# Streaming 1 MB weight blocks as 4 KB pieces from two 512 KB halves, in a hybrid decoder layer on 8 cores

## The chip, the cores and the metric

The kernel runs on all 8 cores of one Trainium2 chip. Cores 0 to 3 are one die, cores 4 to 7 the other. The metric is the device time in microseconds (us) of the slowest core, as the median of several executions. Every core executes the same program on its own share of the tokens, and no core waits for another.

## The reference

One decoder layer is computed on x of 512 tokens by 2048 channels, in float32.

```python
mod = jax.nn.silu(c) @ w_ada[layer] + b_ada[layer]
sh1, sc1, g1, sh2, sc2, g2 = [m[:, None, :] for m in jnp.split(mod, 6, axis=-1)]
u = x * (1.0 + sc1) + sh1
y = token_mixer(u, positions, w_in[layer], w_gla_gate[layer], b_gla_gate[layer],
                gla_norm_g[layer], w_out[layer])
x = layer_norm(DEEPNORM_ALPHA * x + (1.0 + g1) * y, ln1_g[layer], ln1_b[layer])
u = x * (1.0 + sc2) + sh2
y = conv_ffn(u, w_up[layer], conv_w[layer], conv_b[layer], w_down[layer])
x = layer_norm(DEEPNORM_ALPHA * x + (1.0 + g2) * y, ln2_g[layer], ln2_b[layer])
```

The token mixer is one input projection, a gated linear attention group (4 heads), a dilated window attention group (8 heads) and one output projection. The feed-forward part projects 2048 channels up to 2 x 5632, runs a causal convolution of width 3 over the tokens, gates, and projects down. `w_ada` is 2048 x 12288, the projections together are somewhat larger. All the weights are float32.

## The kernel before, in words

Each core owns 64 tokens (and 2 before them), and computes their outputs with all weights of the layer. So each core reads every weight once: about 317 MB, in blocks of mostly 1 MB.

**The blocks.** The host lays the weights out ahead (function `kernel`, lines 1490 to 1590). `w_stream` has 189 blocks, `w_ada_t` has 96, each of 128 partitions (P) by 2048 float32 (SLOT, 8 KB). In memory a block is one contiguous megabyte, the 8 KB row of partition 0, then that of partition 1, and so on. A block of `w_stream` holds two halves of work of 1024 columns (HALF): columns 0 to 1023 of each row are one half, the others the next. `w_first` has 8 blocks of 7296-byte rows.

**The order.** A plan written out ahead (`make_plan`) gives one list of steps that all engines follow. `stream_blocks` reads the order of the loads off it. SyncE's queue (SP, lines 525 to 556) issues one DMA for each block in that order into a ring of buffers: 5 slots of 1 MB (`ring`) up to the feed-forward part, and 8 (with `more`, 3 further slots) in it. Before a load SP waits (L541 and around) until the block that was in the slot has been used up; `freed` gives the semaphore: `w_lo` for weights and `ada_dot` for `w_ada_t`. The last block of all is loaded as two DMAs of 512 KB, one for each half (L547, L548). The DMAs of SP's queue are q1 in the profile. ScalarE issues a few small ones (q10).

**The use of a block.** A weight block is split into a high and a low part, a half (128 x 1024) at a time: ScalarE copies the raw half into a rounded one (`wH`, L593), VectorE subtracts (`wL`, L850), and that frees the raw slot. TensorE then multiplies high and low parts by high and low parts (L1155). A block of `w_ada_t` is multiplied by silu(c) and summed along its row by VectorE in one instruction (L858), which frees the slot. Both read the slot through the same addresses in SBUF, whatever order the bytes came in: partition p, columns 0 to 2047.

Of the kernel before, what the change touches and what calls it, by code (L numbers as in the profile page):

```python
# [29 lines left out]
P = 128  # L30
D = 2048
T = 512
KT = D // P
# [17 lines left out]
SLOT = 2048  # L51
HALF = SLOT // 2
# [256 lines left out]
def ring_slots():  # L309

    late = [(FFN_BLOCK + i) % RING for i in range(RING)] + list(range(RING, RING + MORE))
    slots, before, count, last, seen = [], [], [], {}, {}
    for n in range(len(RING_BLOCKS)):
        s = n % RING if n < FFN_BLOCK else late[(n - FFN_BLOCK) % (RING + MORE)]
        slots.append(s)
        before.append(last.get(s))
        seen[s] = seen.get(s, 0) + 1
        count.append(seen[s])
        last[s] = n
    return slots, before, count  # L320


SLOTS, BEFORE, SLOT_COUNT = ring_slots()
# [19 lines left out]
def build(nc, x_t, x_nat, c_in, pos_rows, w_first, w_stream, w_ada_t, w_gate, vec, tok_rows, span_win,  # L343
# [3 lines left out]
    def sb(name, shape, dt, at=None):  # L347
        size = int(np.prod(shape[1:])) * 4
        if at is None:
            at = used[0]  # L350
            used[0] += (size + 31) // 32 * 32
        assert at + size <= nc.sbuf_usable_end, (name, at + size - nc.sbuf_usable_end)
        return nc.alloc_sbuf_tensor_at(name, shape, dt, offset=at)

    ring = [sb(f"ring{s}", [P, SLOT], F32) for s in range(RING)]
# [108 lines left out]
    S = {n: nc.alloc_semaphore(n) for n in names}  # L464
    x_in = [nc.alloc_semaphore(f"x{s}_in") for s in range(X_RING)]
    landed = [nc.alloc_semaphore(f"ring{s}_in") for s in range(RING + MORE)]
# [4 lines left out]
    def bank(b, rows=P, cols=T):  # L471
        return ps[0:rows, b, 0:cols]

    def block_source(item):
        what, i = item
        if what == "ada":
            return w_ada_t[i], SLOT
        if i < KT // 2:
            return w_first[i], 2 * FIRST_W
        return w_stream[i - KT // 2], SLOT  # L480

    def freed(item):

        what, i = item
        if what == "ada":
            return S["ada_dot"], ADA_RANK[i] + 1
        return low_ready(2 * i + 1)
# [35 lines left out]
    with nc.Block() as block:  # L523

        @block.sync
        def _(sp):

            sp.dma_start(c_row[0:1, :], c_in).then_inc(S["c_in"], 16)
            sp.dma_start(vecs[:], vec).then_inc(S["const_in"], 16)
            for item in BLOCKS:  # L530
                if item[0] == "x":
                    k = item[1]
                    if k >= X_RING:
                        sp.wait_ge(S["uf_ready"], k - X_RING + 1)
                    sp.dma_start(xk[:, k % X_RING, :], x_t[:, k, :]).then_inc(x_in[k % X_RING], 16)
                    continue
                n = BLOCK_AT[item]
                if BEFORE[n] is not None:
                    sp.wait_ge(*freed(RING_BLOCKS[BEFORE[n]]))
                elif SLOTS[n] >= RING:  # L540
                    sp.wait_ge(S["y_step"], 8)  # L541
                source, size = block_source(item)
                if n < len(RING_BLOCKS) - 1:
                    sp.dma_start(ring[SLOTS[n]][:, 0:size], source).then_inc(landed[SLOTS[n]], 16)
                else:

                    sp.dma_start(ring[SLOTS[n]][:, 0:HALF], source[:, 0:HALF]).then_inc(landed[SLOTS[n]], 16)  # L547
                    sp.dma_start(ring[SLOTS[n]][:, HALF:SLOT], source[:, HALF:SLOT]).then_inc(S["last_in"], 16)  # L548

            for c in range(2):  # L550
                cols = slice(c * T, (c + 1) * T)
                sp.wait_ge(S["fin_ready"], c + 1)
                sp.dma_start(out[:, cols], outf[:, cols]).then_inc(S["out_done"], 16)
            sp.wait_ge(S["out_done"], 32)
# [1042 lines left out]
```

## Time and profile before

| | us |
|---|---|
| median of 3 executions, slowest core | 975.34 |
| lowest and highest of the 3 | 974.73, 976.87 |
| span of the profiled execution, slowest core (core 3) | 964.0 |
| spans of the 8 cores in it | 958.9 to 964.0 |
| VectorE busy in it | 846.9 |
| TensorE busy in it | 837.7 |

The profile shows one execution on the slowest core; its span goes from the first to the last instruction. No device time of the profiled execution by itself is listed. The median of the three timed ones lies 11.3 us above the span. The profile gives, for each DMA queue, the packets, the bytes, and the time that the packets took as a share of 16 DMA engines' time. Here one packet is one contiguous piece of a transfer, or the 4 bytes of a semaphore.

### The profile page before, as it was taken

The page shows a single profiled execution, that of the slowest core. Times are in us where ns is not written, and L with a number is a line of the kernel's source. Part 1 is how long each engine was busy: PE and PEld are TensorE (multiplying, and loading weights), DVE is VectorE, ACT ScalarE, POOL GpSimd, SP SyncE. Part 2 cuts the span into 40 slices and gives each one's busy share as a digit, 9 for nine tenths or more (in the row PEclk, how much of TensorE's full clock was granted, in tenths as well). Part 3 has the DMA queues.
Part 4 walks back from the last instruction along what each step waited for, and adds up shares of the span by engine and source line. Part 5 has one row for each costly group of instructions (what it writes and reads, how often), then busy time and mean ns, then how long its engine had stood idle before and what let it go on. Part 6 is the DMA issues. An engine that isn't in the chain of part 4 may idle for free.

```text
span 964.0 us, 10749 instructions; the slowest of 8 cores (958.9 to 964.0 us)
## 1 busy us (share of the span) xinstructions
PE 837.7 (87%) x3834; PEld 550.7 (57%) x3834; DVE 846.9 (88%) x1086; ACT 578.0 (60%) x828; POOL 11.3 (1%) x7
## 2 busy tenths in 40 slices
PE   2767868997898889979999799998987999989986
PEld 1545546784465467968875456554544555545553
DVE  7887888789999999988889889987989988878987
ACT  1311213545444554747676599786776877978873
POOL 0000000000000000000000000000004000000000
PEclk9998999998999999999999889999998999999998
DMA  8999999998999999999999999999999999999993
GB/s 274 329 332 328 343 339 342 341 336 293 335 343 346 318 343 332 330 343 342 329 335 343 344 325 338 344 336 324 346 349 331 339 348 346 330 348 345 341 335 127
DMA packets 46777, 317.88 MB, mean 330 GB/s; under 512 B 5283, under 2 KB 5605, under 8 KB 9856
## 3 DMA queue, kind: packets, MB, share of 16 engines
q1 hardware_dynamic: 45074, 311.32, 95.0%
q10 hardware_dynamic: 1651, 5.89, 2.1%
q8 instruction: 30, 0.49, 0.2%
q14 instruction: 22, 0.18, 0.1%
HBM read 316.40 MB, written 0.52 MB: 329 GB/s over the span
## 4 chain that ended last, share of the span: by engine, by line
DMA 45%; DVE 35%; PE 11%; ACT 5%; issue 4%; DVEq 0%; SPq 0%; ACTq 0%
DMA ring<-w_stream 19%; DMA more<-w_stream 15%; DVE wL L850 14%; PE ps L1155 11%; DMA ring<-w_ada_t 9%; DVE ring L858 8%; DVE wLmore L850 4%; ACT wH L593 3%; DMA ring<-w_first 1%; DVE zL L1034 1%; ACT u2f L795 1%; DVE kA L953 1%; DVE wsum L1000 0%; DMA vecs<-vec 0%; DVE tmp L949 0%
## 5 line engine op out<-in xcount | busy, mean ns | idle before, releaser
L850 DVE TENSOR_TENSOR wL<-ring,wH 128x1024 fp32r<-128x1024 f32 (+1 forms) x230 | 268.3, 1210 | 53.7 <-ACT wH L593 53.2
L593 ACT ACTIVATE wH<-ring 128x1024 fp32r<-128x1024 f32 (+1 forms) x230 | 230.7, 1044 | 110.2 <-DMA ring<-w_stream 98.0
L858 DVE CUSTOM_DVE_ANT_0 ring<-ring,csil 128x2048 f32<-128x2048 f32 x96 | 218.4, 2285 | 15.0 <-DMA ring<-w_ada_t 14.7
L1155 PE MATMUL ps<-uH,wH 128*128 128x512 f32 x208 | 89.1, 429 | 49.4 <-DVE uL L905 29.3
L850 DVE TENSOR_TENSOR wLmore<-ring,wHmore 128x1024 fp32r<-128x1024 f32 x68 | 85.2, 1299 | 7.9 <-ACT wHmore L593 7.7
L1155 PE MATMUL ps<-uL,wH 128*128 128x512 f32 x208 | 87.3, 420 | 0.0
L1155 PE MATMUL ps<-uH,wL 128*128 128x512 f32 x208 | 87.3, 420 | 0.0
L850 DVE TENSOR_TENSOR wLmore<-more,wHmore 128x1024 fp32r<-128x1024 f32 x64 | 75.1, 1217 | 6.7 <-ACT wHmore L593 6.7
L1155 PEld LDWEIGHTS ps<-uH,wH 128*128 128x128 f32 x208 | 41.0, 197 | 68.5 <-issue 35.0
L596 ACT ACTIVATE uH<-tmp,mod 128x512 fp32r<-128x512 f32 x16 | 11.6, 723 | 112.9 <-DVE tmp L900 112.9
L593 ACT ACTIVATE wHmore<-ring 128x1024 fp32r<-128x1024 f32 x68 | 68.5, 1058 | 15.3 <-DMA ring<-w_stream 14.2
L1155 PE MATMUL ps<-wHmore,u2H 128*66 128x512 f32 x176 | 72.1, 410 | 5.3 <-DVE wLmore L850 5.3
L1155 PE MATMUL ps<-wHmore,u2L 128*66 128x512 f32 x176 | 71.6, 407 | 0.0
L593 ACT ACTIVATE wHmore<-more 128x1024 fp32r<-128x1024 f32 x64 | 64.0, 1051 | 12.2 <-DMA more<-w_stream 12.0
L1155 PE MATMUL ps<-wH,u2H 128*66 128x512 f32 x176 | 70.0, 398 | 1.3 <-DVE wL L850 1.3
L1155 PE MATMUL ps<-wLmore,u2H 128*66 128x512 f32 x176 | 71.1, 404 | 0.0
L1155 PE MATMUL ps<-wH,u2L 128*66 128x512 f32 x176 | 70.4, 400 | 0.0
L1155 PE MATMUL ps<-wL,u2H 128*66 128x512 f32 x176 | 70.1, 398 | 0.0
L1155 PE MATMUL ps<-PT,xn 128*128 128x264 f32 x256 | 62.6, 393 | 0.3 <-ACT zt L707 0.3
L1155 PEld LDWEIGHTS ps<-PT,xn 128*128 128x128 f32 x256 | 48.1, 194 | 9.4 <-issue 1.6
L1155 PE MATMUL ps<-wH,zH 128*66 128x128 f32 (+1 forms) x192 | 47.1, 270 | 5.8 <-DVE wL L850 4.8
L1155 PEld LDWEIGHTS ps<-uH,wL 128*128 128x128 f32 x208 | 41.2, 198 | 11.3
(218 smaller groups left out, 1481.2 us busy)
## 6 DMA issues: line engine op xcount, KB each, us to landing
ring<-w_stream SPq DMA_DIRECT2D x140, 1024.0 KB, 15.8
ring<-w_ada_t SPq DMA_DIRECT2D x96, 1024.0 KB, 12.4
more<-w_stream SPq DMA_DIRECT2D x48, 1024.0 KB, 20.7
ring<-w_first SPq DMA_DIRECT2D x8, 912.0 KB, 13.6
xk<-x_t SPq DMA_DIRECT2D x16, 256.0 KB, 14.1
xn<-x_nat ACTq DMA_DIRECT2D x4, 1024.0 KB, 11.5
ring<-w_stream SPq DMA_DIRECT2D x2, 512.0 KB, 19.7
out<-outf SPq DMA_DIRECT2D x2, 256.0 KB, 2.1
```

Of the source, the lines that this page charges most:

```text
L593: A_(split_half(i)[0][:, 0:size], raw, ACT.Copy).then_inc(S["w_hi"], 1)
L596: A_(uH[:, i, :], tmp4[:, i % 2, :], ACT.Identity, bias=mod[:, SHIFT1 + i:SHIFT1 + i + 1])\
L795: A_(u2f[:, k, :], ps[:, UT_BANK[c % 2], f * Q:(f + 1) * Q], ACT.Identity, scale=lnA[:, 0, k:k + 1], bias=lnA[:, 1, k:k + 1]).then_inc(S[" ...
L850: V.tensor_tensor(lo[:, 0:size], raw, hi[:, 0:size].bitcast(F32), ALU.subtract)\
L858: V.tensor_tensor_reduce(out=slot[:], in0=slot[:], in1=csil[:], scale=1.0, scalar=0.0, op0=ALU.mult, op1=ALU.add, accum_out=mod[:, i:i + 1])\
L953: V.tensor_tensor(kA[:, i, :], t1, t2, ALU.add).then_inc(S["rot_step"], 1)
L1034: V.tensor_tensor(zL[:, k, :], zt[:, (i - 1) % 3, :], zH[:, k, :].bitcast(F32), ALU.subtract)\
L1155: return nc.tensor.matmul(out_, lhsT, rhs, start=first, stop=last, skip_group_check=True)
```

## The change

The host lays each block of `w_stream` and `w_ada_t` out as two contiguous halves of 512 KB: the 4 KB of columns 0 to 1023 of partitions 0 to 127, then those of columns 1024 to 2047. The load of a block stays one DMA of 1 MB into the same slot, with three-dimensional patterns on both sides: for each partition, 4 KB from the first half and 4 KB from the second, 512 KB apart. In SBUF every byte lands where it did. The two DMAs of the last block each read one contiguous half. `w_first` and every other load stay as they were.

```diff
+    def sides(halves):
+
+        return halves.rearrange("h p f -> p h f")
+
     def block_source(item):
         what, i = item
         if what == "ada":
-            return w_ada_t[i], SLOT
+            return sides(w_ada_t[i]), SLOT
         if i < KT // 2:
             return w_first[i], 2 * FIRST_W
-        return w_stream[i - KT // 2], SLOT
+        return sides(w_stream[i - KT // 2]), SLOT
...
                 if n < len(RING_BLOCKS) - 1:
-                    sp.dma_start(ring[SLOTS[n]][:, 0:size], source).then_inc(landed[SLOTS[n]], 16)
+                    to = ring[SLOTS[n]][:, 0:size]
+                    if size == SLOT:
+                        to = to.rearrange("p (h f) -> p h f", h=2)
+                    sp.dma_start(to, source).then_inc(landed[SLOTS[n]], 16)
                 else:
 
-                    sp.dma_start(ring[SLOTS[n]][:, 0:HALF], source[:, 0:HALF]).then_inc(landed[SLOTS[n]], 16)
-                    sp.dma_start(ring[SLOTS[n]][:, HALF:SLOT], source[:, HALF:SLOT]).then_inc(S["last_in"], 16)
+                    sp.dma_start(ring[SLOTS[n]][:, 0:HALF], source[:, 0, :]).then_inc(landed[SLOTS[n]], 16)
+                    sp.dma_start(ring[SLOTS[n]][:, HALF:SLOT], source[:, 1, :]).then_inc(S["last_in"], 16)
...
+    def by_half(blocks):
+
+        return np.ascontiguousarray(blocks.reshape(-1, P, 2, HALF).transpose(0, 2, 1, 3))
+
...
-    w_stream = w_stream.reshape(-1, P, SLOT)
-
-    w_ada_t = np.ascontiguousarray(w_ada[0].T).reshape(6 * KT, P, D)
+    w_stream = by_half(w_stream.reshape(-1, P, SLOT))
+
+    w_ada_t = by_half(w_ada[0].T.reshape(6 * KT, P, D))
```

## Rows read from the trace of the kernel before

**Rows 1.** The page: busy time of each engine, share of the span, instructions.

```profile
PE 837.7 (87%) x3834; PEld 550.7 (57%) x3834; DVE 846.9 (88%) x1086; ACT 578.0 (60%) x828; POOL 11.3 (1%) x7
```

**Rows 2.** The page: the DMA engines in 40 slices, packets in all, and SP's queue.

```profile
DMA  8999999998999999999999999999999999999993
...
DMA packets 46777, 317.88 MB, mean 330 GB/s; under 512 B 5283, under 2 KB 5605, under 8 KB 9856
...
q1 hardware_dynamic: 45074, 311.32, 95.0%
```

**Rows 3.** Busy time by stretches: PE, PEld, DVE, ACT, POOL, clock, DMA share, GB/s.

```profile
170.00:230.00 60.00, 58.41 (x236) 44.42 (x235) 50.77 (x49) 32.49 (x36) 0.00 (x0) 0.97 0.95 325
...
345.00:400.00 55.00, 52.60 (x267) 43.08 (x266) 54.08 (x87) 33.37 (x70) 0.00 (x0) 0.97 0.97 333
...
600.00:720.00 120.00, 111.54 (x466) 63.17 (x465) 104.34 (x142) 93.44 (x123) 0.00 (x0) 0.99 1.00 339
...
760.00:910.00 150.00, 141.74 (x602) 83.24 (x603) 130.31 (x176) 121.78 (x174) 0.00 (x0) 0.99 1.00 344
```

**Rows 4.** The chain of waits, 760 to 835 us: start, duration, what.

```profile
785.27 21.23 DMA more<-w_stream
...
806.53 1.07 ACT wH L593
...
807.62 2.38 DVE wL L850 x2
...
810.02 21.95 DMA more<-w_stream
```

**Rows 5.** Waits of SP's own queue: total us, times, longest.

```profile
SPq L544 <- DVE wL L850: 366.5, 126, 12.1
SPq L544 <- DVE mod L858: 261.5, 96, 8.8
SPq L544 <- DVE wLmore L850: 176.2, 61, 9.0
```

**Rows 6.** DMA issues: count, size of each, median us from issue to landing.

```profile
ring<-w_stream SPq DMA_DIRECT2D x140, 1024.0 KB, 15.8
ring<-w_ada_t SPq DMA_DIRECT2D x96, 1024.0 KB, 12.4
more<-w_stream SPq DMA_DIRECT2D x48, 1024.0 KB, 20.7
```

**Rows 7.** SP's issues into the ring: duration in ns, min/median/max.

```profile
L544 SPq DMA_DIRECT2D ring<-w_stream x140: 327/328/555, 138.6 to 925.7; - x140
L548 SPq DMA_DIRECT2D ring<-w_stream x1: 643/643/643, 928.8 to 928.8; - x1
```

**Rows 8.** DMA, 600 to 720 us: packets, and SP's queue.

```profile
DMA packets 5585, 40.70 MB, mean 339 GB/s; under 512 B 620, under 2 KB 620, under 8 KB 620
...
q1 hardware_dynamic: 5580, 40.63, 99.8%
```

**Rows 9.** One of the fastest single microseconds, columns as in rows 3.

```profile
222.75:223.75 1.00, 1.00 (x6) 0.81 (x5) 1.00 (x2) 0.02 (x1) 0.00 (x0) 1.00 1.02 426
```

**Rows 10.** DMA of core 0, 954 to 960 us: the output alone, 2 KB pieces.

```profile
DMA packets 288, 0.52 MB, mean 87 GB/s; under 512 B 32, under 2 KB 32, under 8 KB 288
...
q1 hardware_dynamic: 288, 0.52, 23.4%
```

**Rows 11.** DMA of core 3, 942 to 950 us: the end of the weights.

```profile
DMA packets 401, 1.82 MB, mean 227 GB/s; under 512 B 51, under 2 KB 51, under 8 KB 307
...
q1 hardware_dynamic: 401, 1.82, 60.1%
```

**Rows 12.** The same of core 4.

```profile
DMA packets 253, 0.93 MB, mean 116 GB/s; under 512 B 34, under 2 KB 34, under 8 KB 245
...
q1 hardware_dynamic: 253, 0.93, 36.4%
```

**Rows 13.** DMA of core 3, 0 to 5 us: ScalarE's queue, 2 KB pieces.

```profile
q10 hardware_dynamic: 195, 0.36, 37.8%
```

## The prediction

> **What bounds the kernel now.** I read the busy times first, then the DMA line, then the chain, and priced single pieces last. VectorE and TensorE are busy for 88% and 87% of the span [rows 1], which alone would leave open what bounds it. The DMA engines are busy in nine tenths or more of 37 of the 40 slices [rows 2]. In the stages shown their share is 0.95 to 1.00 until 910 us, and 1.00 through the feed-forward part, where VectorE is at 87% (104.34 of 120 and 130.31 of 150 us) [rows 3]. The reader should see in the chain how these two facts go together: VectorE frees a slot at 785.27 us, the load issued then lands 21.23 us later, ScalarE and VectorE take 3.45 us for that block and free the slot again [rows 4]. A cycle of 24.75 us (785.27 to 810.02) for 8 slots is 8.39 MB, 339 GB/s, the rate of rows 3. The load doesn't take 21 us by itself. It stands behind six others, and the stream of bytes sets when it lands. So a block costs 3.09 us of DMA engines, and whatever is added to a block's transfer time is added to the cycle. VectorE, waiting for ScalarE and that for DMA, gives no cover.
>
> Before 556 us the ring has 5 slots, loads land in some 12 to 16 us [rows 6], and the share is still 0.95 or more [rows 3]. There PE and DVE set single stretches (58.41 us of 60 and 54.08 of 55), in which a slower stream could hide; they leave only 3 of 60 us and 1.7 of 55 us of DMA idle, and some 45 to 945 us, 900 us, can be called bound by transfers.
>
> **The change, part by part.** The instructions of all engines, the order, the slots and the semaphores stay. The bytes stay too, 317.88 MB. What changes is the number of pieces. Of the 189 blocks of w_stream and the 96 of w_ada_t, the last was loaded in 4 KB pieces already (128 for each half); the other 284 are the loads of 1 MB that the profile counts, 140 + 96 + 48 [rows 6]. 284 x 128 = 36,352 pieces of 8 KB become 72,704 of 4 KB. An engine gets 36,352 / 16 = 2,272 pieces more.
>
> *The price of a piece on its engine.* In 600 to 720 us SP's queue moved 5580 - 620 = 4960 pieces of 8 KB in 99.8% of 16 x 120 us: 386 ns each [rows 8]. In the fastest microsecond the same pieces ran at 426 GB/s with a share of 1.02, so 16 x 8192 B x 1.02 / 426 GB/s = 314 ns [rows 9]. So 72 of the 386 ns are waits that come from outside the engine. The output of core 0, 256 pieces of 2 KB and nothing beside them, took 23.4% of 96 us, 87 to 88 ns each [rows 10]. Four of these are 348 ns against 314 for the same bytes in one piece: three more pieces cost 34 ns, **11 ns a piece**. It is a write, not a read, so this is an estimate from the nearest rows.
>
> *The sum's ends.* If each of the 2,272 pieces costs its 11 ns in full, an engine needs 25.0 us more, and all of it lies on the chain: +25. If the waits of 72 ns are what a shared memory makes the engines wait, a piece's own 11 ns pass while the engine would have waited anyway: +0. Two rows show pieces of 4 KB in this kernel, those of the last block. On core 3 they are 256, beside 94 of 8 KB: 60.1% of 128 us less 94 x 386 ns leaves 159 ns each, 318 for 8 KB [rows 11]. On core 4 211 of them, less 8 of 8 KB, come to 206 ns each, 412 for 8 KB [rows 12]. Against 386 ns that is a gain of 68 and a loss of 26. Both are from the last microseconds of the stream, when other cores fall silent, so neither is a price for the whole; they say that the sign isn't settled by this trace.
>
> *What I take.* Of 11 ns I count four tenths as exposed, a bit under half: an engine is held by its own work for 314 of 386 ns, which speaks for exposure, but it waits for 19% of its time even where its share is 1.00, and a piece that asks later waits less. That is 0.4 x 25.0 = 10 us.
>
> A rule of the Trainium skill speaks against the change as well. The page "DMA: Bandwidth & Descriptors", section "Why small descriptors are slow (HBM only)", charges about 3 cycles of 32 bytes to every packet inside the engine. At that page's 850 MHz it is 3.5 ns, and 2,272 of them would be 8 us if all were exposed (an estimate from the page), in place of the 25 that the rows give.
>
> *SP's issue.* A load costs SP 328 ns now, the last half-block load 643 [rows 7]. If an issue with twice the pieces took 643, 284 issues would add 90 us to a queue that spends 366.5 + 261.5 + 176.2 = 804 us waiting for slots [rows 5]. A refill would start 0.3 us later behind six blocks of 3.1 us each. I cost it at nothing. If the cover is gone, as with the 5 slots at 170 to 230 us where the share is 0.95, it is 19 issues x 0.3 us, +6 at most.
>
> *The last block's two loads, the slots' readers:* pieces of 4 KB as before, same addresses in SBUF: nothing.
>
> **Sum:** 964.0 + 10 = 974 for the profiled span; the median stands 11.3 us above the span, so 975.3 + 10 = **985 us**.
>
> **The rivals.**
>
> *Hidden altogether.* The memory and not the engines limits the stream, and piece size is not seen: 975. For it: the rate is alike in stages of quite different work (339, 344, 333 GB/s, rows 3), and single microseconds show that the engines can do 426. Against it: most of an engine's time is its own 314 ns. The page "HBM Reference" of the Trainium skill, section "Specifications (TRN2)", puts a core's share at about 358 GB/s, near the 344 of rows 3. In this case too belongs that the change doesn't do what it says, the pieces still moving as 8 KB; since the two halves of a row lie 512 KB apart I find that hardly possible (0.02).
>
> *Exposed in full:* 975 + 25 = 1000. For it: the share of 1.00 all through the feed-forward part.
>
> *Waits go by the piece.* An engine now jumps 512 KB with every piece and its neighbours' rows stand closer. If each jump brings its own wait, the price is that of core 4's end, 412 against 386 ns, +6.7% of 900 us: 1035. For it: 195 packets of about 2 KB at the start took 37.8% of 80 us, 155 ns each, 620 for 8 KB [rows 13]. Against it: that is the very start, and core 3's end shows no such thing.
>
> *Faster.* The 72 ns of waiting come where several engines hold the same part of memory for the length of an 8 KB row. Pieces half as long, taken from two places, spread that. Its place is every saturated stage, its price the wait: shrunk by a quarter, 18 ns, it outweighs 11 ns and leaves 379 ns for 386, 1.8% of 900 us, -16: 959. It decides the sign from the point where more than 11 of the 72 ns go. For it: core 3's end, 318 ns. Against it: the last microseconds of a pair's work have less traffic anyway. The page "DMA: Bandwidth & Descriptors", section "iDMA fabric", tells of load streams with 4 KiB rows at about 702 GB/s for two cores of one memory at once, 351 each. By that measurement the stage of 339 GB/s would gain 3% and the whole some 20 us (an estimate from the page), near this case.
>
> **How the numbers follow.** The forecast, partly exposed, gets 0.32, with a range of its own of 978 to 995 (the price from 3 to 20 us). Exposed in full 0.12, waits by the piece 0.08: slower 0.52. Hidden 0.22, within 0.2% (2 us, about what a measurement of this kernel can tell from no change). Faster 0.26, mostly between 957 and 973. From 957 to 1003 leaves out the waits by the piece (0.08), some 0.04 below and some 0.04 above: that is the range.
>
> **What would show it.** Packets should read 46,777 + 36,352 = 83,129, and under 8 KB nearly all of them. In 600 to 720 us the share stays 1.00; by the forecast a 4 KB piece takes 195 ns and the rate falls from 339 to about 335 GB/s; exposed in full 198 to 199 ns; hidden 193; by the piece 206; faster under 190. The chain's cycle of 24.75 us goes to 25.0 by the forecast, and its engine parts stay. The prediction is wrong in its ground if the share falls well below 1.00 in the feed-forward part, since then something other than the engines' time for a piece (the issue, the making of the pieces) sets the stream; it is wrong in sign if the rate there rises.

## The result, and the profile after

The changed kernel takes 991.39 us (median of 4 executions, 987.17 to 992.39) beside 975.04 us for the kernel before in the same comparison: 16.4 us more, ratio 1.0153 with a 95% interval of 1.0122 to 1.0184. It is slower, as forecast; 985 was forecast, in a range from 957 to 1003. Medians here are over all executions of a run, and the ratios leave out slow ones, in which one die had a lower clock or the time was over 1.5% above the fastest.

The page of the changed kernel, its engines and its DMA part, answers to [rows 1] and [rows 2]:

```profile
PE 859.4 (87%) x3834; PEld 565.2 (57%) x3834; DVE 847.7 (86%) x1086; ACT 576.2 (58%) x828; POOL 11.3 (1%) x7
...
DMA  9999999997999999999999999999999999999993
GB/s 277 330 320 333 326 326 324 331 325 246 327 338 321 337 332 310 326 334 334 334 326 334 329 331 333 327 335 327 335 326 331 332 333 326 341 333 331 333 332 115
DMA packets 83129, 317.88 MB, mean 321 GB/s; under 512 B 5283, under 2 KB 5605, under 8 KB 82560
...
q1 hardware_dynamic: 81426, 311.32, 95.0%
```

The reader should see three things. The packets are the 83,129 of the prediction, so the pieces do move as 4 KB. The bytes are the same. And the DMA engines are as busy as before (95.0% in a longer span), so they needed more time for the same bytes. TensorE, VectorE and ScalarE executed as many instructions as before. VectorE and ScalarE took the same time for them within 2 us; TensorE was busy for 21.7 us more, at a lower granted clock (below).

Stretches of the changed kernel (columns as in [rows 3]) and SP's queue from 600 to 720 us (as [rows 8]):

```profile
105.00:170.00 65.00, 52.76 (x179) 39.32 (x180) 53.33 (x63) 13.19 (x20) 0.00 (x0) 0.75 0.99 326
170.00:230.00 60.00, 60.00 (x211) 46.73 (x210) 45.27 (x43) 28.18 (x31) 0.00 (x0) 0.78 0.95 313
...
600.00:720.00 120.00, 113.30 (x474) 64.81 (x472) 103.57 (x143) 92.35 (x125) 0.00 (x0) 0.97 1.00 331
...
760.00:910.00 150.00, 140.62 (x586) 82.32 (x585) 128.70 (x171) 120.05 (x169) 0.00 (x0) 0.98 1.00 333
```

```profile
DMA packets 10273, 39.68 MB, mean 331 GB/s; under 512 B 602, under 2 KB 602, under 8 KB 10265
...
q1 hardware_dynamic: 10265, 39.58, 99.8%
```

In the feed-forward part the share is 1.00 as before, and the rate fell from 339 and 344 GB/s [rows 3] to 331 and 333. Of the 10,265 packets 602 are semaphores, so 9663 pieces of 4 KB took 99.8% of 16 x 120 us: 198.3 ns each, 396.6 ns for 8 KB, where one piece of 8 KB took 386 [rows 8]. One piece more costs its engine 10.3 ns. These are the slowest cores of the two profiles; over all eight cores the same reading gives 385.5 ns before and 395.9 after for 8 KB, so 10.4.

The chain of waits, 895 to 960 us, keeps its form [rows 4]. Only the landing is later:

```profile
896.81 21.40 DMA ring<-w_stream
...
918.24 1.07 ACT wH L600
...
919.33 2.37 DVE wL L857 x2
...
921.72 21.95 DMA ring<-w_stream
```

This cycle is 24.91 us, against 24.75. One cycle is too coarse a measure of the loss: SP's queue moved 8.28 MB in this one and 8.59 MB in the 24.75 us before, so the cycles don't hold the same number of bytes.

The profiled span grew by 26 us, from 964.0 to 990.0, more than the medians by 10 us. The profiled execution of the kernel before was a quick one: wherever an execution has both figures, the device time lies 1.8 to 3.3 us above the span (991.8 over 990.0 here), so a span of 964.0 belongs to some 966 us, and not to the median of 975. The profiled executions also differ in the granted clock in 105 to 230 us: 0.75 and 0.78 after (a mixture of the levels 1.2 and 2.4 GHz), where it was 0.92 and 0.97 before. There TensorE became the bound of the changed kernel's profile; the chain has one stretch of it:

```profile
167.21 57.91 PE ps L1162 x200
```

That isn't an effect of the pieces: a run below with 8 KB pieces (even and odd partitions) also has a clock of 0.78 in 170 to 230 us and TensorE busy for 60.00 of 60, and takes the time of before; and the changed kernel on a second chip had 0.88 there. How much of the 10 us the clock made is not shown. So the size of the change is read from the medians and the ratios here, not from the two spans.

### The profile page after: what moved, and what is told of

The parts are those of the page before. It is cut to its first block, busy times and chain, and to the rows that moved or that the text cites. A ratio compares the mean times of both kernels' runs of the same rounds, so it can differ in the third digit from the quotient of the medians.

```text
span 990.0 us, 10749 instructions; the slowest of 8 cores (986.1 to 990.0 us)
## 1 busy us (share of the span) xinstructions
PE 859.4 (87%) x3834; PEld 565.2 (57%) x3834; DVE 847.7 (86%) x1086; ACT 576.2 (58%) x828; POOL 11.3 (1%) x7
## 2 busy tenths in 40 slices
DMA packets 83129, 317.88 MB, mean 321 GB/s; under 512 B 5283, under 2 KB 5605, under 8 KB 82560
## 4 chain that ended last, share of the span: by engine, by line
DMA 51%; DVE 29%; PE 10%; ACT 5%; issue 4%; SPq 0%; DVEq 0%; ACTq 0%
DMA ring<-w_stream 32%; DMA ring<-w_ada_t 13%; DVE wL L857 11%; PE ps L1162 10%; DMA more<-w_stream 7%; DVE ring L865 6%; DVE wLmore L857 5%; ACT wH L600 3%; DVE zL L1041 1%; DVE yc L1139 1%; DVE yc L1145 1%; ACT wHmore L600 1%; ACT u2f L802 0%; DVE wsum L1007 0%; DVE kA L960 0%
## 5 line engine op out<-in xcount | busy, mean ns | idle before, releaser
L1162 PE MATMUL ps<-uH,wH 128*128 128x512 f32 x208 | 94.8, 456 | 46.5 <-DVE uL L912 26.5
L1162 PE MATMUL ps<-uH,wL 128*128 128x512 f32 x208 | 93.2, 448 | 0.0
L1162 PE MATMUL ps<-uL,wH 128*128 128x512 f32 x208 | 93.0, 447 | 0.0
L1162 PEld LDWEIGHTS ps<-uH,wH 128*128 128x128 f32 x208 | 45.2, 217 | 66.7 <-issue 34.5
L1162 PE MATMUL ps<-wHmore,u2H 128*66 128x512 f32 x176 | 74.6, 424 | 4.7 <-DVE wLmore L857 4.7
L1162 PE MATMUL ps<-wHmore,u2L 128*66 128x512 f32 x176 | 74.4, 423 | 0.0
L1162 PE MATMUL ps<-wLmore,u2H 128*66 128x512 f32 x176 | 74.3, 422 | 0.0
L1162 PEld LDWEIGHTS ps<-uL,wH 128*128 128x128 f32 x208 | 45.1, 217 | 12.3 <-issue 1.3
L1162 PEld LDWEIGHTS ps<-uH,wL 128*128 128x128 f32 x208 | 45.2, 218 | 11.5 <-issue 1.3
```

The lines of the kernel that those rows point to most:

```text
L1162: return nc.tensor.matmul(out_, lhsT, rhs, start=first, stop=last, skip_group_check=True)
```

## The experiments

All of them were timed against the kernel before on their own chip, with the ratio and its 95% interval. The runs with even and odd partitions, with half rows out of 8 KB rows and with 16 KB pieces ran on a third chip, all others on the second. My theory was a fixed price for each piece on its DMA engine, nearly always on the path. Its rivals were the memory (the two halves 512 KB apart), SP's longer issue, and a loss that comes from the mixer's five slots.

**The change again, on a second chip.**

> The changed kernel as it is, beside the kernel before on the chip of the three runs that follow. Both theories: 1.012 to 1.022, the size against which the parts are read.

982.81 us, ratio 1.0142 (1.0124 to 1.0160): 0.0142 x 968.6 = 13.8 us. SP's queue of this run, 600 to 720 us:

```profile
DMA packets 10365, 40.04 MB, mean 334 GB/s; under 512 B 607, under 2 KB 607, under 8 KB 10357
...
q1 hardware_dynamic: 10357, 39.94, 99.7%
```

9750 pieces in 99.7% of 1920 us are 196.3 ns each, 392.6 for 8 KB.

**Three times the added pieces.**

```diff
-        return np.ascontiguousarray(blocks.reshape(-1, P, 2, HALF).transpose(0, 2, 1, 3))
+        return np.ascontiguousarray(blocks.reshape(-1, P, 4, HALF // 2).transpose(0, 2, 1, 3))
...
-                        to = to.rearrange("p (h f) -> p h f", h=2)
+                        to = to.rearrange("p (h f) -> p h f", h=4)
```

> As the change, but with four contiguous quarters of 256 KB and pieces of 2 KB: 109,056 pieces more than the kernel before, three times what the change added. Fixed price for each piece: three times the change's loss, 3 x 16.4 = 49 us, 1024 us, ratio 1.050. Rival 'distant halves': the jumps are as frequent as pieces, so three times as well, but if only the number of distant streams counts, about twice, 1008. Rival 'the memory hides pieces in part': less than proportional, under 1010; or more than proportional, over 1035, if waits are by the piece.

1022.01 us, ratio 1.0548 (1.0532 to 1.0564), +53.1 us. The same view of this run:

```profile
DMA packets 19283, 38.35 MB, mean 320 GB/s; under 512 B 596, under 2 KB 596, under 8 KB 19275
...
q1 hardware_dynamic: 19127, 37.99, 99.0%
```

18,531 pieces in 99.0% of 1920 us are 102.6 ns each, 410.3 for 8 KB. The run below with 8 KB pieces that don't adjoin, on the same chip, has

```profile
DMA packets 5627, 41.01 MB, mean 342 GB/s; under 512 B 624, under 2 KB 624, under 8 KB 624
...
q1 hardware_dynamic: 5620, 40.93, 99.8%
```

which is 384 ns for each of its 4996 pieces. So on the slowest cores 8 KB cost 384 ns in one piece, 393 in two and 410 in four, 9 ns for each added piece, both times. Over all eight cores of these three profiles the means are 384.1, 390.6 and 407.6 ns, which is 6.5 ns for the first added piece and 8.5 for each of the next two. The size of the price is known to a few nanoseconds only.

The loss is 53.1 / 13.8 = 3.8 times that of the change on this chip, where three times was expected; with the two intervals it is 3.3 to 4.5 times. At the slowest cores' price an addition of 6816 x 8.8 = 60 us of engine time shows as 53, one of 2272 x 9 = 20 us as 14, and some six or seven microseconds of either would be covered by stretches in which the stream isn't the bound. At the means' price the additions are 53 and 15 us, and nearly nothing is covered. These runs don't tell which. SP's issues also became long in this run, 2.4 us in the median for weight blocks into the first five slots; the DMA engines were busy for 99.7% all the same.

**One part alone, and the other.**

```diff
+def in_halves(i):
+
+    return i >= FIRST_HALF["ua", 0] // 2
...
-        return sides(w_stream[i - KT // 2]), SLOT
+        block = w_stream[i - KT // 2]
+        if in_halves(i):
+            return block.rearrange("p s -> (p s)").rearrange("(h p f) -> p h f", h=2, p=P), SLOT
+        return block, SLOT
```

The second run has `i < FIRST_HALF["ua", 0] // 2`, and w_ada in halves.

> Only the 132 blocks of the feed-forward part in 4 KB pieces, 131 of the 284 (46%). Fixed price on engines that are always busy there (share 1.00): 46% of the change's loss or a bit more, some 8 to 10 us. Rival 'the loss comes from the mixer, where five slots give less cover and the TensorE clock dips': under 4 us.

> The other part alone: w_ada and the 57 blocks of w_stream ahead of the feed-forward part, 153 of 284 blocks (54%). Fixed price: 54% of the loss or less, 6 to 9 us, and together with the run that changes the feed-forward part alone it gives the whole. Rival 'the loss comes from the mixer': over 12 us.

Feed-forward part alone: 976.49 us, ratio 1.0086 (1.0070 to 1.0103), +7.9 us. The rest alone: 974.89 us, 1.0081 (1.0053 to 1.0110), +6.3 us. The two medians give 14.2 us, the whole change 13.8. The loss is spread with the pieces, and it is no peculiarity of the mixer. For the feed-forward part 131 x 128 / 16 = 1048 pieces for each engine at 9 ns are 9.4 us, and 7.9 show by the medians (8.3 by the ratio); for the rest 1224 are 11.0, and 6.3 show by the medians, 7.8 by the ratio. The intervals, 6.8 to 10.0 and 5.1 to 10.7 us, don't show that one part covers more of its price than the other.

**SP's issue, with the jumps taken out.** Each contiguous half has its own DMA.

```diff
                     if size == SLOT:
...
-                    sp.dma_start(to, source).then_inc(landed[SLOTS[n]], 16)
+                        for h in range(2):
+                            sp.dma_start(ring[SLOTS[n]][:, h * HALF:(h + 1) * HALF], source[:, h, :])\
+                                .then_inc(landed[SLOTS[n]], 16)
```

The counts that the readers wait for are doubled to match, here and wherever a load is two DMAs.

> The changed kernel's layout, but each block is loaded by two DMAs of 128 partitions, each one contiguous half of 512 KB in pieces of 4 KB. Pieces as in the change, issues and 4-byte packets doubled, and an engine reads one half and then the other, in place of jumping between them. Fixed price for each piece: the changed kernel's time plus up to 2.6 us, 1.000 to 1.003 of it. Rival 'SP's issue delays the refill': over 10 us more than the changed kernel, as each load then costs SP two issues. Rival 'jumps between the halves': back near the kernel before.

984.57 us, 1.0164 (1.0148 to 1.0181): by the ratios 2.1 us above the changed kernel, inside the 2.6 us that its added semaphores may cost. An engine that reads one half and then the other gains nothing over one that changes between them with every piece.

**Twice the issues with 8 KB pieces, first by runs of 64 partitions.**

```diff
-                    sp.dma_start(ring[SLOTS[n]][:, 0:size], source).then_inc(landed[SLOTS[n]], 16)
+                    for rows in (slice(0, P // 2), slice(P // 2, P)):
+                        sp.dma_start(ring[SLOTS[n]][rows, 0:size], source[rows]).then_inc(landed[SLOTS[n]], 16)
```

> The kernel before with each load of the ring as two DMAs of 64 partitions, in pieces of 8 KB as before: twice the issues on SP's queue (292 more), the same number of data pieces, 16 more semaphore packets of 4 bytes for each issue. Fixed price for each data piece: the time of before, plus at most 292 x 9 ns = 2.6 us for the semaphore packets, ratio 1.000 to 1.003. Rival 'SP's issue is what the change made longer (328 to 368 ns) and that delays the refill': two issues cost over 300 ns more for each load where the change cost 40, so the loss would be several times the change's 16 us, ratio over 1.03.

1319.22 us, 1.3448 (1.3380 to 1.3515). By its mark, over 1.03, this run spoke for SP's issue and against my theory; neither expected the size. SP's queue, 600 to 720 us:

```profile
DMA packets 4578, 30.06 MB, mean 251 GB/s; under 512 B 914, under 2 KB 914, under 8 KB 914
...
q1 hardware_dynamic: 4569, 29.95, 101.1%
```

SP isn't what it waits for, for the DMA engines are busy all the time. 3655 pieces of 8 KB took 531 ns each in place of 386. The edit had changed a second thing, where the engines write: 64 partitions in a row at once. So it was run again with the same number of issues and pieces, but every second partition, `slice(0, P, 2)` and `slice(1, P, 2)`.

> As the run with two DMAs of 64 partitions for each block (1.345), but one takes the even partitions and the other the odd ones. If that loss came from the place in SBUF that all engines write at once (one half of the partitions): near the kernel before, 1.000 to 1.006, since pieces are 8 KB again. If it came from the number of issues, or from 4 pieces for an engine in each DMA: again over 1.3.

971.87 us, 0.9995 (0.9974 to 1.0015). SP's queue, 600 to 720 us, and the stretch with the low clock:

```profile
DMA packets 6234, 40.90 MB, mean 341 GB/s; under 512 B 1245, under 2 KB 1245, under 8 KB 1245
...
q1 hardware_dynamic: 6227, 40.82, 99.7%
```

```profile
170.00:230.00 60.00, 60.00 (x211) 47.22 (x211) 45.90 (x45) 29.89 (x32) 0.00 (x0) 0.78 0.90 307
```

4982 pieces took 384 ns each. Twice the issues on SP's queue cost nothing that can be measured, though each took 590 to 597 ns in the median, 1.2 us for a block. In the changed kernel an issue takes 368 ns where it took 328, and now and then far more; into the three further slots (`more`) the median of 48 is 860 ns:

```profile
L551 SPq DMA_DIRECT2D ring<-w_stream x140: 367/368/3551, 141.2 to 951.0; - x140
```

That is less than the 1.2 us a block that cost nothing in the run with even and odd partitions, so it is taken to be off the path. The single issues of 3 us and more have no run of their own.

**Pieces of 8 KB that don't adjoin.**

```diff
-            return w_ada_t[i], SLOT
+            return w_ada_t[i // 2, :, i % 2, :], SLOT
...
-        return w_stream[i - KT // 2], SLOT
+        n = i - KT // 2
+        return w_stream[n // 2, :, n % 2, :], SLOT
```

> The kernel before in pieces of 8 KB, but two blocks interleaved in memory: a block's rows stand 16 KB apart, so no piece follows the one before it in memory. Fixed price for each piece: the time of before, 0.998 to 1.002. Rival 'pieces that do not adjoin cost waits in the memory': half or more of the change's loss, over 1.007.

The host interleaves the blocks in pairs, so that a block's rows stand 16 KB apart. 966.96 us, 0.9974 (0.9955 to 0.9993). Pieces with gaps of their own length cost nothing. The small gain didn't survive as a lever (last but one experiment below).

**Pieces of 4 KB with 256 bytes between them.**

```diff
-        return halves.rearrange("h p f -> p h f")
+        return halves[:, :, 0:HALF]
...
-        return np.ascontiguousarray(blocks.reshape(-1, P, 2, HALF).transpose(0, 2, 1, 3))
+        return np.pad(blocks.reshape(-1, P, 2, HALF), ((0, 0), (0, 0), (0, 0), (0, 64)))
```

> Blocks keep their 8 KB rows, but 256 bytes of padding stand between the two 4 KB halves of a row and after it, so each load has 256 pieces of 4 KB that lie next to each other in memory, with no jump of 512 KB. Theory 'a fixed price for each piece on its DMA engine': as slow as the changed kernel, 1.015 to 1.017 of the kernel before (990 to 992 us), packets 83,129. Rival 'the two distant halves disturb the memory': back to the kernel before, 0.998 to 1.004. Both at once would stand between.

990.25 us, 1.0217 (1.0201 to 1.0233), outside the 1.015 to 1.017 that my theory gave. The halves lie side by side, and it is not faster than the changed kernel on the same chip but 7 us slower. SP's queue, 600 to 720 us:

```profile
DMA packets 10383, 40.09 MB, mean 334 GB/s; under 512 B 613, under 2 KB 613, under 8 KB 10375
...
q1 hardware_dynamic: 10375, 39.99, 99.4%
```

9762 pieces took 195.5 ns each, 391 for 8 KB, as with halves 512 KB apart (393). So distant halves aren't the cause of the price. Why the padded rows lose more in the whole isn't settled; an issue took 540 ns there.

**Half rows out of 8 KB rows.** Layout as before, one DMA for the left 4 KB of every row and one for the right.

```diff
-                    sp.dma_start(ring[SLOTS[n]][:, 0:size], source).then_inc(landed[SLOTS[n]], 16)
+                    if size == SLOT:
+                        for h in range(2):
+                            cols = slice(h * HALF, (h + 1) * HALF)
+                            sp.dma_start(ring[SLOTS[n]][:, cols], source[:, cols]).then_inc(landed[SLOTS[n]], 16)
...
```

> The kernel before's layout in memory (8 KB rows), each block loaded by two DMAs, the 4 KB left half of every row and then the right halves: pieces and issues as in the run that loads each contiguous half with its own DMA, only the layout in memory differs (pieces 8 KB apart in place of adjoining). Fixed price for each piece, layout indifferent: ratio 1.015 to 1.018, the same as that run (1.0164). Rival 'layout counts': more than 0.4% away from it, either way.

1008.21 us, 1.0358 (1.0326 to 1.0389). Here my theory failed its test: with the same pieces and issues as the run of contiguous halves (1.0164, on the other chip), layout alone cost 1.9% more. The chips don't explain it: the change itself gave 1.0153 and 1.0142 on two. SP's queue from 230 to 500 us, this run:

```profile
DMA packets 22144, 82.90 MB, mean 307 GB/s; under 512 B 2453, under 2 KB 2453, under 8 KB 21616
...
q1 hardware_dynamic: 21552, 78.50, 89.6%
q10 hardware_dynamic: 576, 4.19, 4.5%
```

and the run of contiguous halves:

```profile
DMA packets 23593, 88.19 MB, mean 327 GB/s; under 512 B 2614, under 2 KB 2614, under 8 KB 23064
...
q1 hardware_dynamic: 23000, 83.77, 93.9%
q10 hardware_dynamic: 576, 4.19, 5.0%
```

Of the semaphores 64 in each are q10's. A piece took 89.6% of 4320 us / (21,552 - 2389) = 202 ns against 93.9% / (23,000 - 2550) = 198 ns, so most of this further loss isn't in the time of a piece; the engines stood idle for 6% of the time (89.6 + 4.5 = 94.1) where they did for 1%. What they waited for, whether one engine that lagged behind or a late issue, no run told apart. For the change it means this: pieces of 4 KB have a price, and a layout in which a DMA skips every second 4 KB has another on top, which the contiguous halves avoid.

**Fewer pieces than before.**

```diff
+PAIR = {}
+for n in range(FFN_BLOCK, len(RING_BLOCKS) - 2):
+    if (n - FFN_BLOCK) % 8 in (0, 2, 5):
+        PAIR[n], PAIR[n + 1] = "first", "second"
...
+                    flat = w_stream[i:i + 2].rearrange("b p s -> (b p s)").rearrange("(p s) -> p s", p=P)
+                    sp.dma_start(both[SLOTS[n]][:], flat).then_inc(landed[SLOTS[n]], 16)
```

> The other direction: the kernel before, but in the feed-forward part six of every eight blocks are loaded in pairs, one DMA of 2 MB in pieces of 16 KB into two neighbouring slots; 98 blocks, 6272 pieces fewer, 392 for each engine. Fixed price of some 9 ns for each piece: 3.5 us of engine time less, ratio 0.995 to 0.998, unless the refill, which now waits for two slots, takes it back. Rival 'the loss of the change is not a price for each piece': 1.000 or more.

978.65 us, 1.0065 (1.0047 to 1.0083): slower, where 0.995 to 0.998 was expected. By its mark, 1.000 or more, this run alone doesn't speak for my theory. Its DMA lines, 600 to 720 us, and the page's rate in 40 slices:

```profile
DMA packets 3530, 41.10 MB, mean 343 GB/s; under 512 B 387, under 2 KB 387, under 8 KB 387
...
q1 hardware_dynamic: 3522, 41.00, 99.3%
```

```profile
GB/s 284 331 329 334 338 339 340 341 326 224 326 351 338 326 325 341 341 333 335 345 336 336 345 279 327 345 343 345 342 338 337 345 342 346 351 330 340 347 342 85
```

In this window it does what a price for each piece says: 99.3% of 1920 us for 41.00 MB are 381 ns for 8 KB, 3 less than 384, where 0.375 pieces fewer at 9 ns are 3.4. But that is no more than the readings spread: from 760 to 900 us the means of eight cores are 382.4 here and 383.5 in the run with even and odd partitions. The time is lost at the entry of the part. The 24th slice, of 24.4 us, moved 279 GB/s where its neighbours have 327 to 345; at 340 it would have moved 1.5 MB more, 4.4 us. On all eight cores the DMA engines were busy for only 88 to 93% of 560 to 600 us. I take this to be the refill that waits for two slots; that is argued, not tested.

> The run with 16 KB pieces in the feed-forward part, and for w_ada and the other weights the layout of two interleaved blocks (8 KB pieces 16 KB apart), which gave 0.9974 alone. If both effects are real and add up: 0.992 to 0.996. If the layout's gain was chance: as the run with 16 KB pieces alone.

977.53 us, 1.0049 (1.0030 to 1.0068). Against 1.0065 the layout's gain is within the intervals. No version here beats the kernel before by more than the 0.26% of the interleaved 8 KB rows, which this run doesn't confirm.

## Why the prediction came out as it did

- **What bounds the kernel** held: share 1.00 in the feed-forward part before and after, landings later, engine work the same, rate down.
- **The number of pieces** held: 83,129 packets.
- **The price of a piece**, 11 ns from four small writes against one fast read, was of the right size or somewhat high: 10.3 ns by the two first profiles, 9 ns by the slowest cores on the second chip, 6.5 to 8.5 by the means of eight cores there. The sum "exposed in full" was 25.0 us; with 6.5 to 10.3 ns it is 15 to 23. It rests on writes of 2 KB by one core with nothing beside them, so that it fits reads of 4 KB this well is partly luck. Whether the price lies in reading, in writing or in fetching the piece no run told apart.
- **The exposed share, four tenths, was the term that I mis-sized.** It was reasoned from the engines' waits of 72 of 386 ns: a piece that asks later waits less, so 8 KB in two pieces should have cost the engine only 0.4 x 11 = 4 ns more. The runs show 6.5 to 10.4 ns in mid stream, where the share is 1.00: of the 11 ns, 0.6 to 0.95 were exposed there and not 0.4. By the slowest cores' readings 8 KB in four 2 KB pieces take 410 ns; less the 348 ns of the pieces themselves [rows 10] 62 remain as waits, and with 4 KB pieces, 318 ns by [rows 11], some 75 of 393, against 72.

  In time, of the 25.0 us in full 16.4 appeared on the first chip and 13.8 on the second, 0.66 and 0.55 in place of 0.4, and the forecast of 10 us came 4 to 6 us short. The first result, 991.4, lies nearly midway between the forecast, 985, and the rival "exposed in full", 1000. Against the price as measured, 14 of 15 to 20 us showed on the second chip, 16 of 23 on the first, and 53 of 53 to 60 for the threefold dose: seven tenths to nearly all. That the rest was covered by stretches bound by TensorE and VectorE is argued, not shown. How often TensorE is the bound differs between executions: it has 10% of the chain in the changed kernel's profile and 38% in that of the even and odd partitions.
- **The range**, 957 to 1003, held no change (975) and a gain as well, so that the result lies in it says little. The forecast's own part of it, 978 to 995, holds the result; it had a chance of 0.32.
- **The anchor.** "The median stands 11.3 us above the span" set the time of one execution beside the span of a quicker one. It did no harm to the 985, as 10 us were added to the median; the 974 for the profiled span was missed by 16.
- **The mark "195 ns a piece, 335 GB/s"** was missed: 198.3 ns and 331, the mark of full exposure in mid stream. (196.3 ns and 334 on the second chip, between the marks.) The mark of 25.0 us for the chain's cycle was met by 24.91 in name only, as the cycles hold different numbers of bytes.
- **SP's issue at nothing** held: the issue did become longer (328 to 368 ns, 860 in the median into `more`), and twice the issues gave 0.9995.
- **The rivals.** "Hidden altogether" fell, and with it the reading that equal rates in unlike stages show a limit of memory alone. "Faster" fell: a piece took 196 to 198 ns, not under 190. "Waits go by the piece" fell for the layout of the change, as a piece took 196 to 198 ns and not 206; its price, layout, does exist elsewhere, in the half rows out of 8 KB rows.
- **The Trainium skill.** "DMA: Bandwidth & Descriptors", section "Why small descriptors are slow (HBM only)", led to 3.5 ns for a piece and 8 us if all exposed. The direction agrees. The size by these runs is 6.5 to 10.4 ns. In the case "faster", the estimate from the Trainium skill's page "DMA: Bandwidth & Descriptors", section "iDMA fabric", was summed wrongly: 351 GB/s in place of 339 over 900 us would be some 30 us, not 20. The rate with 4 KB pieces was 331 to 334 GB/s here, not 351.

## What to carry to other kernels

Where DMA engines are busy all the time, count pieces as well as bytes: here every further piece cost its engine 6.5 to 10.4 ns at 2 and at 4 KB, and seven tenths to nearly all of that appeared in the time. Don't count on waits that an engine has from outside to absorb its own added work; here they absorbed less than half of it. And a doubled number of issues cost nothing here, where SP waits for slots, but splitting a load into two runs of 64 partitions did.

## What the runs showed of the hardware that I had not expected

- Two DMAs of 64 adjoining partitions in place of one of 128 made a piece of 8 KB take 531 ns in place of 384, and the kernel 34% slower; the same with even and odd partitions cost nothing. The page "SBUF — State Buffer" of the Trainium skill, section "Door 1: The DMA port swizzle", says that bandwidth depends on how many of the 16 ports the partitions reach, and puts partitions 0 to 63 on the even ports alone. By that rule each such DMA uses half the ports. The two runs agree with it in direction; a piece took 1.38 times as long, not twice.
- An issue of a load with 256 pieces took SP 368 ns, one with 128 pieces 328, and single ones of the former up to 3551 ns; with four pieces of 2 KB for each partition the median was 2440 ns for weight blocks into the first five slots.
- Pieces of 4 KB taken out of 8 KB rows by two DMAs cost 1.9% more than from contiguous halves; 8 KB pieces out of 16 KB rows cost nothing (0.9974).
- The granted clock from 170 to 230 us was 0.97 in one profile, 0.88 in another and 0.78 in others, with the same TensorE instructions in the program. At 0.78 TensorE was busy for 60.00 of 60 us there and moved into the chain (57.91 us).
